# One split step and four DVE blocks moved earlier in the Winograd units, and four operand splits moved later in the bridge

**Profile.** The page is one execution under the profiler, slowest core; times in us unless marked ns, Lnnn a source line. Parts: engine busy times, 40 slices in busy tenths (PEclk is TensorE's granted clock), DMA queues, the critical chain, the costliest instruction groups (busy, mean ns, idle before and its releaser), DMA issues.

```text
span 2635.0 us, 45325 instructions
## 1 busy us (share of the span) xinstructions
PE 2499.2 (95%) x18401; PEld 2415.4 (92%) x18401; DVE 1680.9 (64%) x2558; ACT 951.1 (36%) x1553; POOL 399.7 (15%) x426
## 2 busy tenths in 40 slices
PE   5999999999999997999999999999999799999995
PEld 5999999998878897999999999999999799999994
DVE  6334443444665456767777777777777448897887
ACT  4232222224443224434444443444444213333342
POOL 5102020213431174000000000000000110110000
PEclk9999999999999998999999999999999899999997
DMA  5324242432212223434434444433443774857523
GB/s 152 95 82 127 76 125 82 121 95 65 65 47 78 65 84 110 136 105 146 141 120 131 134 148 138 142 125 125 146 132 121 219 188 124 233 141 201 168 87 118
DMA packets 336480, 325.15 MB, mean 123 GB/s; under 512 B 12192, under 2 KB 311664, under 8 KB 334848
## 3 DMA queue, kind: packets, MB, share of 16 engines
q1 hardware_dynamic: 272144, 208.70, 26.3%
q0 software_dynamic: 63456, 108.84, 13.8%
q10 hardware_dynamic: 688, 4.85, 0.5%
HBM read 263.22 MB, written 59.57 MB: 123 GB/s over the span
## 4 chain that ended last, share of the span: by engine, by line
PE 80%; DVE 10%; ACT 4%; DMA 3%; issue 2%; POOL 1%; SPq 0%; ACTq 0%; DVEq 0%
PE G L711 19%; PE G L1139 17%; PE G L1189 13%; PE A L1139 11%; PE G L737 7%; PE G L723 4%; PE G L1106 2%; PE A L1106 2%; DMA draw<-in_w_ffn_down 2%; DVE ul L2049 2%; DVE t L2041 2%; ACT uh L1500 1%; DVE unit_raw L2041 1%; ACT lg L1353 1%; PE A L801 1%
## 5 line engine op out<-in xcount | busy, mean ns | idle before, releaser
L1669 DVE TENSOR_TENSOR wl<-raw,wh 128x512 fp32r<-128x512 f32 x200 | 163.9, 823 | 396.3 <-ACT wh L1214 396.0
L1189 PE MATMUL G<-opd,dwh 128*128 128x288 f32 x2016 | 406.4, 298 | 9.7 <-DVE dwl L2281 6.3
L1189 PEld LDWEIGHTS G<-opd,dwh 128*128 128x128 f32 x2016 | 325.9, 190 | 11.3 <-issue 6.8
L711 PE MATMUL G<-xh,wh 128*128 128x288 f32 (+1 forms) x1344 | 302.5, 306 | 1.5 <-POOL xl L2338 1.5
L1214 ACT CAST wh<-raw 128x512 fp32r<-128x512 f32 x232 | 143.4, 620 | 440.9 <-PE G L711 311.9
L1189 PE MATMUL G<-opd,dwl 128*128 128x288 f32 x1008 | 298.6, 296 | 0.0
L711 PE MATMUL G<-xl,wh 128*128 128x288 f32 (+1 forms) x1344 | 290.2, 297 | 0.0
L711 PE MATMUL G<-xh,wl 128*128 128x288 f32 (+1 forms) x1344 | 289.3, 296 | 0.0
L2049 DVE TENSOR_TENSOR ul<-unit_raw,uh 128x1024 fp32r<-128x1024 f32 x160 | 195.5, 1222 | 92.7 <-ACT uh L1500 90.2
L2049 DVE TENSOR_TENSOR ul<-t,uh 128x1024 fp32r<-128x1024 f32 x120 | 147.0, 1226 | 151.9 <-ACT uh L1500 151.1
L711 PEld LDWEIGHTS G<-xh,wh 128*128 128x128 f32 x1344 | 215.6, 189 | 20.5 <-issue 17.4
(11 more groups left out here) (320 smaller groups left out, 6179.6 us busy)
## 6 DMA issues: line engine op xcount, KB each, us to landing
raw<-in_w_in SPq DMA_DIRECT2D x168, 256.0 KB, 2.9
unit_raw<-in_w_ffn_gate SPq DMA_DIRECT2D x40, 1024.0 KB, 7.6
unit_raw<-in_w_ffn_up SPq DMA_DIRECT2D x40, 1024.0 KB, 7.6
op_dram<-stage POOLq DMA_DIRECT2D x54, 576.0 KB, 3.4
draw<-in_w_ffn_down SPq DMA_DIRECT2D x32, 640.0 KB, 6.3
opd<-op_dram POOLq DMA_DIRECT2D x28, 720.0 KB, 15.8
raw<-in_w_out SPq DMA_DIRECT2D x64, 256.0 KB, 2.7
draw<-in_w_ffn_down SPq DMA_DIRECT2D x32, 512.0 KB, 5.2
```

The lines of the kernel that those rows point to most:

```text
L711: mm = pe.matmul(G[:, par, n, 0:nt], w[:, q, k, :], x[:, kk, t0 + n * nt:t0 + (n + 1) * nt], start=one, stop=(kk == KT - 1 and w is wl))
L1189: mm = pe.matmul(out, w[q % RING][:, k, :], x[:, hl, k, :], start=(j in (0, 1, 3, 5) and k == 0 and n == 0), stop=(k == hk - 1 and n == 2) ...
L1669: dve.tensor_tensor(to[:, q], of[:, q], f32(high[:, q]), ALU.subtract).then_inc(piece_lo, 1)
```

**Starting point.**

| what | value |
|---|---|
| median of 3 runs | 2635.9 us (2634.82 to 2638.43) |
| the profiled execution's own time | 2636.57 us |
| its span in the profile | 2635.0 us |
| busy: PE, DVE, ACT, POOL | 2499.2 us (95%), 1680.9 us (64%), 951.1 us (36%), 399.7 us (15%) |
| chain that ended last, by engine | PE 80%, DVE 10%, ACT 4%, DMA 3%, issue 2%, POOL 1% |

**Task.**

```python
z = x @ w_in                                  # then retention and sliding-window attention
h = LN(alpha * x + concat(A, B) @ w_out)
f = silu(h @ w_ffn_gate) * (h @ w_ffn_up)     # 2048 -> 5632, gate and up
y = LN(alpha * h + f @ w_ffn_down)            # 5632 -> 2048, all float32
```

**Modification.** Three edits, all of order; no work is added or taken away. In unit step order on DVE, the last of the four split steps (`split_lo(e, 3)`) goes from step 6 of the up unit to step 5. At step 0 of each unit, the blocks 0 and 1 of the unit before come ahead of this unit's first `weight_lo` (at the other steps they stay behind it). In the bridge, the four splits of the second operand (`f_split(1, k)` on ACT and the subtraction into `fl[1]` on DVE) go from one in each of iterations 0 to 3 to two in iteration 2 and two in iteration 3.

```diff
@@ ACT, bridge
             for r in range(BRIDGE):
-                if r < KP:
-                    f_split(1, r)
+                if r in (2, 3):
+                    for k in (2 * r - 4, 2 * r - 3):
+                        f_split(1, k)
@@ DVE, split
                 elif (par, j) == (1, 3):
                     split_lo(e, 2)
-                elif (par, j) == (1, 6):
+                elif (par, j) == (1, 5):
                     split_lo(e, 3)
@@ DVE, unit
                 for j in js:
+                    if j == 0:
+                        before(j)
                     weight_lo(u, par, j, slots[j])
...
-                    before(j)
+                    if j:
+                        before(j)
@@ DVE, bridge
             for r in range(BRIDGE):
-                if r < KP:
-                    dve.wait_ge(f_hi, KP + r + 1)
-                    dve.tensor_tensor(fl[1][:, r, :], f_raw[:, r, :], f32(fh[1][:, r, :]), ALU.subtract).then_inc(f_lo, 1)
+                if r in (2, 3):
+                    for k in (2 * r - 4, 2 * r - 3):
+                        dve.wait_ge(f_hi, KP + k + 1)
+                        dve.tensor_tensor(fl[1][:, k, :], f_raw[:, k, :], f32(fh[1][:, k, :]), ALU.subtract).then_inc(f_lo, 1)
```

**Forecast.** PE was taken to bound the kernel: 2635.9 - 20.8 (up units' last product) - 13.9 (bridge wait) - 2 (bridge clock, an estimate) = 2599 us, range 2590 to 2612.

**Outcome.** The edit saved 1.7% of the run time.

| | before | after |
|---|---|---|
| median of 4 runs | 2637.16 us (2634.82 to 2639.63) | 2590.86 us (2589.85 to 2593.02) |
| span of the profiled run | 2635.0 us | 2589.3 us |
| PE busy | 2499.2 us (95%) | 2490.1 us (96%) |

The ratio is 0.9825 with a 95% interval of [0.9808, 0.9842]: 46.3 us faster. The prediction was 2599 us, between 2590 and 2612, so the measured time lies inside the range, 0.9 us from its fast end. The sum was 8 us short: it took off 36.7 us where 46.3 were measured, and it started from a median of the kernel before that the fourth run raised by 1.3 us.

What follows compares the result with a forecast made beforehand.

Steps and rivals of the forecast that it cites:

- two places: PE's idle at the up units' last product, 20.8 us, and in the bridge, 13.9 us; all expected to go.
- the units, taken as 20.8 us: Up units' last product: PE idles about 1.16 us in each of 18 units, ended by DVE's block 0; all goes.
- the two waits: PE waiting for block 0 on DVE in up units, 20.8 us, and for bank eviction in the bridge, 13.9 us.
- With the split a step earlier ACT's copy no longer waits: Up units: ACT's copy overwrites what the last split step on DVE (0.38 us) frees; moved earlier, it causes no wait.
- both DVE steps: Up units, line to block 0: the last split step (0.38 us) and next unit's remainder (1.23 us) both leave it.
- The prediction's own argument: Up units: the remainder's 1.23 us alone exceeds the 1.16 us of idle, so the whole 20.8 us should go.
- The bridge, 13.9 us and about 2 for the clock: Bridge: PE's 13.9 us eviction wait goes, plus an estimated 2 us from the granted clock no longer dipping.
- the reload has two iterations to land: Bridge: with splits in iterations 2 and 3, f's load has two iterations to land, so the 13.9 us go.
- The way to slower: Step 5: DVE behind ACT's store-bound cast holds PE 3 us in 18 units, ending near 2653 us; slower given 0.03.

**Why the prediction was right, and 8 us short.**

**What bounds the kernel, and the main cause.** The forecast said that PE bounds the kernel and stood still at two places, and that all of both would go. That held. In the trace, the time up to the first matmul of the bridge fell from 2059.33 to 2028.73 us (30.6 us), the bridge from 117.64 to 101.51 us (16.1 us), and what follows took 1.0 us longer (458.03 to 459.06, a stretch that took 456.0 to 459.1 us over the seven profiled runs): 30.6 + 16.1 - 1.0 = 45.7 us, the difference of the two spans. The 40 units alone became 31.2 us shorter (from 1132.11 to 2059.33 us before, from 1132.74 to 2028.73 after); what stands before them took 0.6 us longer. The main cause of the 46.3 us is the order of DVE's queue at a unit's start: with blocks 0 and 1 moved ahead of the next unit's first weight remainder, and nothing else, the kernel took 2605.56 us where the kernel before took 2638.53. The second cause is the bridge: with its edit alone (the second operand's splits moved to iterations 2 and 3) the kernel took 2620.97 us.

**The term that was mis-sized: the units, taken as 20.8 us, measured 31.2.** The prediction read the idle column of one row, 20.8 us in 18 up units, 1.16 us each. A stall costs more than its idle time, and there were stalls that the column hardly shows. The matmuls of the kernel before around the stall of an up unit and of a gate unit (start, us):

```profile
1312.07 0.29 PE L1139 MATMUL A<-plain_h,ul 128*128 128x288 f32 x1
1313.52 0.37 PE L1139 MATMUL A<-oph,uh 128*128 128x288 f32 x1 [1.16 <-DVE cu L2059]
1313.72 0.29 PE L1139 MATMUL A<-opl,uh 128*128 128x288 f32 x1
...
1335.85 0.29 PE L1139 MATMUL G<-plain_h,ul 128*128 128x288 f32 x1
1336.24 0.37 PE L1139 MATMUL G<-oph,uh 128*128 128x288 f32 x1
1336.44 0.29 PE L1139 MATMUL G<-opl,uh 128*128 128x288 f32 x1
```

Matmuls that follow each other start every 0.133 us (144 in 19.20 us) but are drawn 0.29 us long. So a gap is seen as idle only where it is longer than the drawn tail of the matmul before it, and the first start after a stall is late by 1313.52 - 1312.07 - 0.13 = 1.32 us, where the column says 1.16; the next one comes after 0.20 us, another 0.07. That is 1.38 us for an up unit. For a gate unit it is 0.39 - 0.13 + 0.07 = 0.32 us (with unrounded starts), where the column shows 1.7 us in all for 18 of them and names no releaser:

```profile
L1139 PE MATMUL G<-oph,uh 128*128 128x288 f32 x640 | 190.8, 298 | 1.7
```

Together they are the 1.70 us by which a pair became shorter, and 18 x 1.70 = 30.6 us. The rest of the 31.2 is mostly starts late by up to 0.2 us in the two pairs that carry no split, where the column shows nothing. In the page the same thing stands as the drop of PE's busy time, 9.1 us: all stalls together had 20.8 + 1.7 + 13.9 = 36.4 us of idle, and 36.4 + 9.1 = 45.5 us, against the 45.7 of the spans. The time still fell inside the range, by 0.9 us: the two waits and what ends them were right, but that the range held with this term 10.4 us too small was in part luck. The Trainium skill (Perfetto Trace Analysis, Tensor Engine Instruction) says that the end of a PE instruction is an estimate of the profiler, "a model, not a measurement"; the rows agree, since 0.29 us drawn and 0.133 us from start to start cannot both be time in which the array is held.

**That gate units have the same stall was missed.** The order of DVE's queue is the same in both kinds of unit, so the change acts on both; the row of the gate units was passed over because its idle was small. With the split step alone moved, their stall stays as it was: a gate unit then takes 22.73 us, in place of the 22.40 with the blocks in front.

**"With the split a step earlier ACT's copy no longer waits": true, and not needed.** The prediction counted both DVE steps as taken out of the line and gave no share to either. They overlap. With blocks 0 and 1 moved ahead of the remainder and nothing else, the kernel gains 33.0 us; with the last split step moved one step earlier and nothing else, 24.4 us; and the whole change with the split step put back took 2590.84 us against 2590.86 with it moved. The prediction's own argument had half of the reason, that the remainder's 1.23 us is more than the 1.16 us of idle. The other half is the cast that ACT made for this remainder, 1.06 us in the chain of before:

```profile
1310.70 1.06 ACT uh L1500
```

Block 0 needs only the copy before that cast, so cast and remainder (1.23 us) leave the line together, 2.29 us against the 1.38 that a stall cost.

**The bridge, 13.9 us and about 2 for the clock: 15.9 against 16.1 measured.** In the trace of before the starts jump from 2065.55 to 2079.78 us, 14.1 us more than the usual step, and the matmuls after the pause start every 0.24 us instead of 0.133 until 2083.99, which is another 2.0 us. The granted clock of those stretches before (span of the stretch, busy and count of PE, PEld, DVE, ACT, POOL; then the granted clock):

```profile
2066.00:2079.70 13.70, 0.00 (x0) 0.00 (x0) 1.49 (x3) 1.71 (x3) 0.76 (x1) 0.66 0.93 278
2079.70:2086.00 6.30, 6.22 (x32) 6.25 (x33) 2.65 (x5) 0.62 (x1) 0.00 (x0) 0.65 0.32 86
2086.00:2177.00 91.00, 90.96 (x690) 90.72 (x688) 39.70 (x58) 17.77 (x29) 11.93 (x16) 1.00 0.71 193
```

A mean of 0.65 is a mix of the two levels, 1.2 and 2.4 GHz: PE had stood for 14 us, came back at the lower one (0.50 from 2079.80 to 2084.00 us) and rose to full in this stretch (1.00 from 2084.20 to 2086.00). Without the pause the bridge's clock is 1.00 throughout.

**That the reload has two iterations to land** held, with 4.4 us of room. After the change it was issued at 2036.28 us and took 14.7 us (10.6 before), so it landed near 2051.0; ACT's first split came at 2055.36. With only DVE's subtractions moved to the later iterations and ACT's splits left where they were, PE still paused (12.1 us), and the kernel gained 3.8 us: moving the wait in DVE's queue alone is not enough.

**The way to slower** (DVE standing at the earlier split step, behind a cast that waits for a store) did not come about: after the change the split step runs at 1304.12 us with no idle before it, and PE does not wait in the units at all.

**What to carry to other kernels.**

Price a stall of PE by the distance of matmul starts against the usual one, or by the period of the loop, not by the idle column: here the column said 20.8 us in the up units and the 40 units became 31.2 us shorter, and a stall of 0.32 us was nearly invisible in it. Where a queue is in order, put the small operation that frees a buffer someone waits for ahead of the large one that nobody needs yet; when two edits shorten the same line, try them apart, since one may be enough. The Trainium skill (Perfetto Trace Analysis, Optimization Strategy) takes consistent bubbles on the engine that should be saturated as a sign that SBUF or PSUM may have run out; here the gap that came round every 46.50 us was a PSUM bank taken over within the unit, and it went by releasing the bank earlier, without another bank.

**What the hardware showed that was not expected.**

With PE no longer pausing, the bridge's transfers, some 24 MB before and after, crowd together: over its 101.4 us the DMA engines are busy for 0.85 of the time at 238 GB/s (0.73 at 205 GB/s over 117.7 us before), and from 2025 to 2072 us they stand at 9 tenths or more. ACT now waits there for weights, which it did not in the bridge before, and PE does not notice. The waits of the kernel after, from 2028 to 2131 us:

```profile
ACT wh_d L1214 <- DMA raw_d<-in_w_ffn_down: 16.4, 4, 8.1
```

After the pause of 12.1 us that was left when only DVE's subtractions were moved in the bridge, PE also started again at the lower clock (0.50 from 2085.05 to 2088.50 us), one matmul every 0.24 us up to 2088.54 us, whereas behind the up unit's stall of 1.2 us shown above the granted clock is 1.00 (1313.50 to 1316.00 us) and the matmuls start every 0.13 us again from the second one on.
